# State-space steps, one gate and a phase table moved to other places in a two-layer trunk

**Profile.** How to read it: one execution, slowest core, us unless ns; L and a number is a source line. 1 busy time by engine, 2 the same in 40 slices (tenths; PEclk the granted TensorE clock), 3 DMA queues, 4 the chain that set the end, 5 groups by cost and what they waited for, 6 DMA issues and landing times.

```text
span 1699.6 us, 23390 instructions
## 1 busy us (share of the span) xinstructions
PE 1636.6 (96%) x8800; PEld 1419.0 (83%) x8800; DVE 1345.2 (79%) x1195; ACT 1057.5 (62%) x994; POOL 204.7 (12%) x219
## 2 busy tenths in 40 slices
PE   5999999999999998899999999999999999999997
PEld 5989889999899896788888888888888888888885
DVE  6899566444778946788988988988988978988986
ACT  5654444434565534576777777767767767767775
POOL 3754245000205400000000000000000000000000
PEclk8999999999999999899999999999999999999998
DMA  6533454565543344899999999999999999999992
GB/s 170 171 105 119 135 174 152 178 194 177 170 154 120 112 149 174 301 364 353 358 371 335 359 363 337 365 363 337 360 358 341 358 352 356 352 354 359 360 370 99
DMA packets 236943, 453.73 MB, mean 267 GB/s; under 512 B 13018, under 2 KB 87034, under 8 KB 236874
## 3 DMA queue, kind: packets, MB, share of 16 engines
q1 hardware_dynamic: 235861, 451.51, 75.0%
q0 software_dynamic: 736, 1.21, 0.3%
q10 hardware_dynamic: 277, 0.08, 0.0%
HBM read 451.72 MB, written 1.05 MB: 266 GB/s over the span
## 4 chain that ended last, share of the span: by engine, by line
PE 84%; DVE 9%; issue 3%; ACT 2%; DMA 1%; SPq 0%; DVEq 0%; ACTq 0%
PE bank L1406 25%; PE bank L1408 24%; PE bank L1407 24%; PE bank L1402 8%; DVE conv_acc L1109 2%; PE bank L1685 1%; DVE raw_lo L937 1%; DVE unit_lo L1237 1%; DVE arena L1080 1%; ACT unit_hi L849 1%; DMA arena<-in_w_in 1%; DVE hT_lo L984 1%; DVE picked_lo L1295 1%; PE bank L1703 0%; PE bank L1704 0%
## 5 line engine op out<-in xcount | busy, mean ns | idle before, releaser
L1237 DVE TENSOR_TENSOR unit_lo<-arena,unit_hi 128x2048 fp32r<-128x2048 f32 x336 | 764.4, 2289 | 126.6 <-ACT unit_hi L849 125.5
L849 ACT ACTIVATE unit_hi<-arena 128x2048 fp32r<-128x2048 f32 x336 | 643.9, 1919 | 214.1 <-PE bank L1408 214.1
L1406 PE MATMUL bank<-unit_hi,picked_hi 128*128 128x512 f32 x896 | 354.4, 396 | 1.7 <-DVE unit_lo L1237 1.6
L1408 PE MATMUL bank<-unit_hi,picked_lo 128*128 128x512 f32 x896 | 349.5, 390 | 0.0
L1407 PE MATMUL bank<-unit_lo,picked_hi 128*128 128x512 f32 x896 | 348.9, 389 | 0.0
L1406 PE MATMUL bank<-hT_hi,raw_hi 128*128 128x256 f32 x832 | 242.9, 292 | 14.6 <-DVE raw_lo L937 8.0
L937 DVE TENSOR_TENSOR raw_lo<-arena,raw_hi 128x2048 fp32r<-128x2048 f32 x75 | 182.8, 2441 | 85.7 <-ACT raw_hi L616 85.0
L1407 PE MATMUL bank<-hT_lo,raw_hi 128*128 128x256 f32 x832 | 238.7, 287 | 0.0
L1408 PE MATMUL bank<-hT_hi,raw_lo 128*128 128x256 f32 x832 | 238.5, 287 | 0.0
L1406 PEld LDWEIGHTS bank<-unit_hi,picked_hi 128*128 128x128 f32 x896 | 168.3, 188 | 38.2 <-DVE unit_lo L1237 4.6
L1408 PEld LDWEIGHTS bank<-unit_hi,picked_lo 128*128 128x128 f32 x896 | 168.2, 188 | 35.9
(11 more groups left out here) (317 smaller groups left out, 1896.0 us busy)
## 6 DMA issues: line engine op xcount, KB each, us to landing
arena<-in_moe_w_gate SPq DMA_DIRECT2D x112, 1024.0 KB, 6.5
arena<-in_moe_w_up SPq DMA_DIRECT2D x112, 1024.0 KB, 6.5
arena<-in_moe_w_down SPq DMA_DIRECT2D x112, 1024.0 KB, 6.2
arena<-in_w_in SPq DMA_DIRECT2D x42, 1024.0 KB, 5.0
arena<-in_ffn_w_gate SPq DMA_DIRECT2D x11, 1024.0 KB, 5.2
arena<-in_ffn_w_up SPq DMA_DIRECT2D x11, 1024.0 KB, 5.2
arena<-in_ffn_w_down SPq DMA_DIRECT2D x11, 1024.0 KB, 5.0
arena<-in_w_o SPq DMA_DIRECT2D x8, 1024.0 KB, 4.9
```

Of the source, the lines that this page charges most:

```text
L849: act.activation(unit_hi[:, q], unit_raw[:, r], ACT.Copy).then_inc(g["split_hi"], 1)
L1237: dve.tensor_tensor(unit_lo[:, q], unit_raw[:, r], unit_hi[:, q].bitcast(F32), ALU.subtract).then_inc(g["split_lo"], 1)
L1406: pe.matmul(o, lhs_hi, rhs_hi, start=first, stop=False)
L1408: return pe.matmul(o, lhs_lo, rhs_hi, start=False, stop=last)
```

**Old kernel.**

| what | before |
|---|---|
| median of 3 runs | 1701.1 us (1701.03 to 1701.94) |
| profiled execution, its own time | 1701.38 us |
| its span | 1699.6 us |
| TensorE, VectorE, ScalarE, GpSimd busy | 96%, 79%, 62%, 12% |
| mean granted clock of TensorE | 0.986 |
| first product with weights starts | 19.64 us |
| TensorE busy, 80 to 100 us (layer 0, k tiles and scores) | 14.99 of 20 us |
| TensorE busy, 500 to 520 us (layer 1, the same place) | 17.96 of 20 us |
| TensorE's wait for GpSimd's rotated states, each layer | 1.5 us |

**Computes.**

```python
h = rmsnorm(x, g_mix[l])
q, k, v, fz, u, cz, gz = jnp.split(h @ w_in[l] + b_in[l], SPLITS, axis=-1)
att = fox_attention(q, k, v, log_sigmoid(fz))
ssm = s5_ssm(u, ...)      # x_t = a_bar x_{t-1} + b_bar u_t ; y = Re(C x) + d u ; glu(gelu(y))
conv = conformer_conv(cz, ...)   # 31 taps, layer norm, silu
gates = jax.nn.sigmoid(gz).reshape(B, L, 3, D)
merged = gates[:, :, 0] * (att @ w_att_out[l]) + gates[:, :, 1] * (ssm @ w_ssm_out[l]) \
       + gates[:, :, 2] * (conv @ w_conv_out[l])
x = x + merged @ w_o[l]
x = x + feed_forward(rmsnorm(x, g_ffn[l]))
```

**Change tried.** The state parameters are loaded and transposed first, and the first part of their arithmetic (`first_turn` on VectorE, `state_functions` on ScalarE) stands ahead of the first norm; the powers `rot_pow` move from VectorE to GpSimd, which then builds the phase table before its other work. The input is loaded in two halves, layer 0's parameter rows are split over two queues, those of layer 1 are loaded after four weight units. In the mixers, `states_in` and `rotate`/`scan` of each pair come earlier, gate 0 comes ahead of the scores, `states_out(1)` stands behind gate 6, the glu products behind gate 8, and the plain gates are 1, 2, 5 and 6 instead of 1, 2, 6 and 7.

```diff
-PLAIN_GATES = (1, 2, 6, 7)
+PLAIN_GATES = (1, 2, 5, 6)
 # SyncE
-            sp.dma_start(x_sb[:], t["x"][0].rearrange("(a p) d -> p a d", p=P)).then_inc(g["x_in"], 16)
+            for a, sem in enumerate(("x_in", "x_in_1")):
+                sp.dma_start(x_sb[:, a], t["x"][0, a * P:(a + 1) * P]).then_inc(g[sem], 16)
                 if n == 1:
+                    parameter_rows(sp, 0, slice(5, 9))
+                if n == TRUNK_RING:
                     parameter_rows(sp, 1)
-                if n == 2:
 # GpSimd
-            pool.wait_ge(g["mats_in"], 128)
-            matrix_b(0, 0)
-            whole_h(0)
+            pool.wait_ge(g["dve_turn"], 1)
+            for n in range(7):
+                zr, zi = rot_pow[:, 0, n], rot_pow[:, 1, n]
+                put(pool.tensor_tensor(sm[:, 12], zr, zr, ALU.mult))
+                put(pool.tensor_tensor(sm[:, 13], zi, zi, ALU.mult))
+                link(pool.tensor_tensor(rot_pow[:, 1, n + 1], zr, zi, ALU.mult))
+                put(pool.tensor_tensor(rot_pow[:, 0, n + 1], sm[:, 12], sm[:, 13], ALU.subtract))
+                link(pool.tensor_tensor(rot_pow[:, 1, n + 1], rot_pow[:, 1, n + 1], rot_pow[:, 1, n + 1], ALU.add))
...
+                    if l == 0 and 2 * w == HT:
+                        pool.wait_ge(g["pe_params"], 3)
 # ScalarE, ahead of the layers
-            parameter_rows(act, 0)
+            parameter_rows(act, 0, slice(0, 3))
+            state_functions()
...
-                    high_until(1)
+                    high_until(0)
 # VectorE
+            first_turn()
             for l in range(DEPTH):
...
                 low_until(m0 + U_Q + 1)
-                conv_taps(l, 6, 14)
-                low_until(m0 + U_K)
-                conv_taps(l, 14, 22)
-                low_until(m0 + U_K + 1)
-                conv_taps(l, 22, 30)
-                low_until(m0 + last_gate(0))
                 rotate(l, 0)
                 scan(l, 0)
-                low_until(m0 + last_gate(1))
+                low_until(m0 + U_K)
+                conv_taps(l, 6, 12)
+                low_until(m0 + U_K + 1)
+                conv_taps(l, 12, 16)
+                rotate(l, 1)
+                scan(l, 1)
+                low_until(m0 + last_gate(0))
+                conv_taps(l, 16, 24)
                 softmax_max(l, 0)
...
 # TensorE
+                states_in(l, 0)
                 for b in range(2):
                     feature_tiles(6 + b, m0 + U_Q + b)
                 for b in range(2):
                     pe.wait_ge(S_["act_qk"], l * PER["act_qk"] + 4 + 4 * b)
                     feature_tiles(6 + b, m0 + U_K + b)
                     if b == 0:
-                        states_in(l, 0)
+                        states_in(l, 1)
+                gate_jobs(l, 0, 1)
                 scores(l, 0)
-                gate_jobs(l, 0, 1)
-                states_in(l, 1)
-                gate_jobs(l, 1, 3)
+                gate_jobs(l, 1, 2)
+                states_out(l, 0)
+                gate_jobs(l, 2, 3)
+                states_in(l, 2)
                 probs_transposed(l, 0)
                 gate_jobs(l, 3, 4)
                 attention(l, 0)
-                states_out(l, 0)
+                states_in(l, 3)
                 gate_jobs(l, 4, 5)
-                states_in(l, 2)
                 scores(l, 1)
-                gate_jobs(l, 5, 6)
-                states_in(l, 3)
-                gate_jobs(l, 6, 8)
+                gate_jobs(l, 5, 7)
+                states_out(l, 1)
+                gate_jobs(l, 7, 8)
                 probs_transposed(l, 1)
```

More of the change, by code:

```diff
@@ L226, in hybrid_trunk @@
         rows_in = [ctx.enter_context(nc.semaphore(f"rows_in{l}")) for l in range(DEPTH)]
-        g = sems("x_in states_in mats_in side_in gain_in final_in out_done "
+        g = sems("x_in x_in_1 dve_turn states_in mats_in side_in gain_in final_in out_done "
                  "trunk_hi trunk_lo trunk_used pe_params act_params "
@@ L278, in hybrid_trunk @@
         split_at = {}
-        plain_at = {}
+        glu_at, out_at = {}, {}
         plain_gate = {}
@@ L297, in hybrid_trunk @@
                 load(free, k_tiles(w[:, c:c + 256]))
-            plain_at[l] = len(loads)
-            load((S_["pe_glu"], l * PER["pe_glu"] + 2), k_tiles(t["ssm_w_glu"][l]))
+                if n == 8:
+                    glu_at[l] = len(loads)
+                    load((S_["pe_glu"], l * PER["pe_glu"] + 2), k_tiles(t["ssm_w_glu"][l]))
+            out_at[l] = len(loads)
             for i in range(4):
@@ L351, in hybrid_trunk, with parameter_rows @@
         block = ctx.enter_context(nc.Block())
-        def parameter_rows(engine, l):
+        def parameter_rows(engine, l, some=slice(0, 9)):
             for at, src in ((BI, t["b_in"][l, U_AT:N_IN].rearrange("(r n) -> r n", n=P)),
@@ L362, in parameter_rows @@
                             (LB, t["conv_ln_b"][l].rearrange("(r n) -> r n", n=P)),
-                            (CWC, t["conv_w"][l].rearrange("k (r n) -> (k r) n", n=P))):
+                            (CWC, t["conv_w"][l].rearrange("k (r n) -> (k r) n", n=P)))[some]:
                 engine.dma_start(rows[at:at + src.shape[0], l, :], src).then_inc(rows_in[l], 16)
@@ L422, in _, with put @@
             done = [0]
+            def put(ins):
+                done[0] += 1
+                ins.then_inc(g["pool_order"], 1)
             def link(ins):
@@ L524, in _ @@
                     pool.wait_ge(S_["dve_bu"], l * PER["dve_bu"])
-                pool.wait_ge(g["dve_states"], 1)
-                pool.wait_ge(g["pe_params"], 3)
                 j0 = l * NJ
@@ L548, in _ @@
                         pool.wait_ge(S_["pool_phase"], (l + 1) * PER["pool_phase"])
-                if l:
-                    matrix_b(l, 0)
+                if l == 0:
+                    pool.wait_ge(g["mats_in"], 128)
+                matrix_b(l, 0)
+                if l == 0:
+                    pool.wait_ge(g["dve_states"], 1)
                 scaled_c(l)
                 matrix_c(l, 0)
-                if l:
-                    whole_h(l)
+                whole_h(l)
                 for half in range(2):
@@ L593, in layer_params @@
             def layer_params(l):
-                act.wait_ge(g["pe_params"], (1, 3)[l])
+                act.wait_ge(g["pe_params"], 2 + l)
                 act.activation(cols[:, l], bank[7 - l][:, 0:NROW], ACT.Copy).then_inc(g["act_params"], 1)
@@ L600, in state_functions @@
                 act.activation(sm[:, 0], sm[:, 0], ACT.Exp).then_inc(g["act_trig"], 1)
+                parameter_rows(act, 0, slice(3, 5))
                 act.wait_ge(g["dve_theta"], 2)
@@ L632, in norm @@
                                ACT.Sqrt).then_inc(S_["act_sd"], 1)
-                if m == 0:
-                    act.wait_ge(g["x_in"], 16)
                 def deviation(a):
@@ L643, in norm @@
                     c = slice(h * 512, (h + 1) * 512)
+                    if m == 0 and h == 0:
+                        act.wait_ge(g[("x_in", "x_in_1")[a]], 16)
                     if m:
@@ L728, in probs_out @@
                     act.activation(probsT[:, h], bank[h][:, 0:384], ACT.Copy).then_inc(S_["act_pt"], 1)
+            parameter_rows(act, 0, slice(0, 3))
+            state_functions()
             for l in range(DEPTH):
                 norm(2 * l, GM)
+                high_until(split_at[l] + 1)
                 act.wait_ge(g["side_in"], 16 * (8 + 6 * l))
                 act.activation(small_hi[:].rearrange("p k (a n) -> p k a n", a=2), forget_w, ACT.Copy).then_inc(g["small_hi"], 1)
-                if l == 0:
-                    state_functions()
                 m0 = split_at[l]
@@ L785, in _ @@
                 gate_sigmoids(l, 3, 4)
+                high_until(m0 + last_gate(6))
                 attention_out(l, 0)
@@ L788, in _ @@
                 high_until(m0 + last_gate(7))
+                exps(l, 1)
                 gate_sigmoids(l, 5, 6)
                 high_until(m0 + last_gate(8))
-                exps(l, 1)
+                probs_scaled(l, 1)
                 gate_sigmoids(l, 6, 7)
                 high_until(m0 + last_gate(9))
-                probs_scaled(l, 1)
+                act.wait_ge(S_["dve_z"], l * PER["dve_z"] + 2)
+                act.activation(ssm_g[:], ssm_z[:], ACT.Gelu_apprx_tanh).then_inc(S_["act_gelu"], 1)
                 gate_sigmoids(l, 7, 8)
@@ L798, in _ @@
                 gate_sigmoids(l, 8, 9)
+                attention_out(l, 1)
                 high_until(m0 + last_gate(11))
[L800 to L803, removed]
+                act.wait_ge(S_["pe_glu"], l * PER["pe_glu"] + 2)
+                act.activation(ssm_sig[:], halves(5)[:, :], ACT.Sigmoid).then_inc(S_["act_glu"], 1)
+                gate_sigmoids(l, 9, 10)
                 act.wait_ge(S_["dve_ln"], l * PER["dve_ln"] + 3)
                 act.activation(ln_r[:], ln_r[:], ACT.Sqrt).then_inc(S_["act_ln"], 1)
-                act.wait_ge(S_["pe_glu"], l * PER["pe_glu"] + 2)
```

(69 more changed lines are left out.)

**Outcome.** Change in run time: +2.0%.

| | before | changed |
|---|---|---|
| median | 1701.4 us (4 runs) | 1735.88 us (1734.18 to 1736.14, 4 runs) |
| ratio | | 1.0203, 95% interval 1.0191 to 1.0216 |
| span of the profiled execution | 1699.6 us | 1732.5 us |
| first square of the first norm, ScalarE | 7.32 us | 13.81 us |
| first product with weights | 19.64 us | 23.16 us |

The change is 34.5 us slower. Of the 32.9 us between the spans, 3.5 are there at the first product, 12.8 more come until layer 1 begins, 16.6 in layer 1's mixer; the experts behind take as long as before. The mixer is counted here up to the router, with the products with `w_o` in it, which start at 645 us in the kernel before.

The account below looks back on a forecast made before the run. TensorE, busy 96% of the span, was taken as the bound, so only its gaps could be won. Layer 0 +3, layer 1 +9 and start -9 gave +3 to +4 us: 1705 us, range 1695 to 1712.

Parts of the forecast that it names:

- The wait ahead of gate 0: Each layer: VectorE's 12.9 us of work between last k tile and gate 0, against TensorE's 5.8 us, makes a 7.1 us wait.
- The last k tile: Each layer: GpSimd's rotating back overlaps the six taps before it, delaying the last k tile by 2 us.
- The credit in layer 0: Layer 0's k tiles: waits of 3.0 and 2.0 us and a second stretch at clock 0.50, about 8 us, counted as won.
- The second half of the mixer: Each layer loses its 1.5 us wait for GpSimd; no new wait was listed there.
- The start: Before the mixers: 4.4 us wait and about 3 us of clock removed, first product perhaps 1.5 us forward; 9 us taken.
- The clock: Half clock after the new gap before gate 0, 3.4 us in each layer, as in layer 0 before.
- The way to 1692 us: Taps undisturbed, gate 0 gap only 4.3 us, clock holds, each layer pays under 5 us; chance of faster 0.22.
- the prediction's own credits: Start 9 us; layer 0's k tiles about 8 us; layer 1's kT wait 2.0 us; each layer's GpSimd wait 1.5 us.

**Why the prediction was wrong.**

The direction was right, which had been given a chance of 0.46, and the mechanism named, a new wait ahead of gate 0, is there; but that wait is not what made the forecast fail. 1705 us was forecast (1695 to 1712), 1735.9 was measured. Against the terms of its sum, the start gained 3.3 us instead of 9, layer 0 lost 18 instead of 3, and layer 1 lost 16.6 instead of 9. Two steps of it failed: the old waits at layer 0's k tiles were counted as won, and the second half of the mixer was taken for free of new waits.

**Main cause.** The new order puts state and convolution work of VectorE ahead of the weight halves and maxima that TensorE needs next, and part of it runs beside GpSimd, where it is up to 3.6 times slower. With only VectorE's order mended (the last k tile's low half ahead of the taps, gate 0's ahead of the second rotation, eight taps behind the second softmax maximum) the kernel took 1714.3 us instead of 1735.9. With the new start but the old mixers it took 1697.7 us, so the mixers cost 38.2 us, and 21.6 of them went with VectorE's order. For the other 16.6 us only the waits are known (in layer 1 2.7 us at gate 0, 1.4 and 1.1 around the third pair and the first softmax, 2.7 at the second attention, and a lower clock behind them); how they divide between VectorE's, ScalarE's and TensorE's order and the choice of plain gates stays open.

**The wait ahead of gate 0** was put at 7.1 us a layer, from 12.9 us of VectorE's work against one k tile of 5.8 us. Measured: 8.4 us in layer 0 and 6.2 in layer 1. This step held in its mechanism and nearly in its size, though in part by luck: VectorE's work took 14.5 us in layer 0 and 13.7 in layer 1, as the four taps ran beside GpSimd too, while in layer 1 the k tile took 7.5 us instead of 5.8, as the clock had just fallen. With gate 0's low half put ahead of the second rotation, and nothing else, the kernel was 11.6 us faster.

**The last k tile** was put at 2 us of delay, for GpSimd working beside the six taps ahead of it. It waited 3.9 us in layer 1 and 1.8 in layer 0. The term was mis-sized in layer 1: all six taps ran at 1.44 us beside GpSimd instead of 0.40, and the split behind them took 3.12 us instead of 2.29.

**The credit in layer 0.** The prediction gave back 8 us there, as if the old waits at the k tiles (3.0 us for a low half, 2.0 for kT) and the half clock behind them would go. Only the wait for kT went. The first k tile waits 4.0 us in the changed kernel, and as long with the new start and the old mixers. The credit was read off the kernel before without asking what ends that wait, which is VectorE, busy 19.3 of 20 us from 80 to 100 us in the kernel before. A new wait of 3.0 us for GpSimd's `b_mat`, which now stands behind the phase table while the first pair's products stand earlier, was not in the sum at all. By the two traces layer 0's mixer cost 18.2 us instead of 3.

**The second half of the mixer** is the step that failed most plainly. The wait of 1.5 us for GpSimd's rotated states, ahead of the products for the second half of y (y1), was said to disappear in each layer. It grew to 3.9 us, with another 1.3 to 1.6 us at the attention behind. y1 had been moved from behind the second attention to behind gate 6, while eight taps (9.5 us) were put ahead of the fourth rotation. The prediction had timed the first half engine by engine and took the second for granted. With y1 moved one gate later, and nothing else, the kernel took 1734.6 us, only 1.3 less, as TensorE then waited 5.3 us at gate 8 for ScalarE, which waited for VectorE's maximum. With only the eight taps moved it took 1727.2 us, 8.7 less.

**The start** was credited with 9 us; alone it gave 3.3 (1697.7 against 1701.0 us, ratio 0.9982, 0.9972 to 0.9991). The 4.4 us wait between the products of the first two weight units went as forecast. But the first product came 3.5 us later, not 1.5 earlier. Four small ScalarE activations for the state terms, which wait for parameters that land at 7.0 us and for VectorE's arithmetic between them, and two more table loads of 1.28 us now stand ahead of the norm, whose first square starts at 13.8 instead of 7.3 us. The Trainium skill, in "ScalarE: Activation LUTs", section "What ACT_TABLE_LOAD costs", puts a load at about 1283 ns and adds a drain of about 1380 ns for every switch to another set. The load agrees with the trace, 1.28 us; the drain isn't seen here, as the load for the sine starts 0.02 us after the exponential ahead of it and the sine 0.01 us after the load.

**The clock** was priced at 3.4 us a layer. In layer 1 the mixer grew by 16.6 us, of which waits are 15.2 - 3.5 = 11.7; 4.9 us remain, since the clock fell behind three waits (at the last k tile, gate 0 and y1) and not one.

**The way to 1692 us**, with a loss of under 5 us in each layer, doesn't add up to that: with the prediction's own credits (9 us at the start, 9.5 in layer 0, 3.5 in layer 1) it gives 1689.

**What to carry to other kernels.**

When work of an in-order engine is moved earlier, write down for every consumer behind it what now stands between its last two inputs, through the whole stage and not only where the first gap shows; a wait that is taken away at one place may only uncover the next one on the same late engine, as y1 and gate 8 did here. A wait in the kernel before is a gain only if what ends it moves too. Filler work such as convolution taps, which slow down beside GpSimd, belongs where GpSimd is idle, not right behind the scan that starts it.

**What the runs showed of the hardware.**

- VectorE and GpSimd hold each other up here. A tap of 128x256 with two inputs in SBUF takes 0.40 us with GpSimd idle and 1.44 us beside its 1.35 us operations; GpSimd's first operation, started 0.05 us behind a split of 2.29 us, takes 3.39 us instead of 1.27. The rotations' operations with one input in PSUM keep 0.69 us beside GpSimd, while in layer 0 those with both inputs in SBUF go from 0.69 to 0.94 and 1.53 us, and the first four scans from 1.80 to 5.52 us together. The 60 such taps of layer 1 took 35.9 us before, 47.9 after and 40.5 with VectorE's order mended. The Trainium skill, in "SBUF — State Buffer", section "Who interferes with whom", says that a VectorE instruction with two SBUF inputs contends with a GpSimd one that reads SBUF, and that the port pair they share is an exclusive lock. The trace agrees: 1.44 us is near one GpSimd operation in front of each tap.
- TensorE's granted clock fell to its lower level, 0.50, behind idle times of 6.2 and 8.4 us. It fell behind 3.9 us too (0.65 from 524 to 528 us), and behind 2.7 us with VectorE's order mended (0.57 from 519 to 523 us), while behind 2.0 us in the kernel before it stayed at 1.00 (508 to 516 us). A wait is thus worth more than its length: behind the 6.2 us, products of gate 0 start 0.21 us apart instead of 0.12 for 4.3 us, a loss of about 2 us.
